# Late attention steps moved: query transposition at head 41, norm steps spread out, Silu at head 56 and behind the last exponential

## The chip, the cores and the metric

One core of one Trainium2 chip runs the kernel. The metric is the device time of one launch in microseconds, as the median of several runs. Engines in the text: PE is TensorE (PEld its weight loads), DVE is VectorE, ACT is ScalarE, POOL is GpSimd, SP is SyncE, which issues most of the DMAs.

## The reference

One layer of a decoder over a prompt of 1024 tokens and a decode batch of 8 x 8 tokens, width 1024, all in float32. What matters here, for the prompt:

```
h    = rms_norm(x);  z = h @ w_in            # u_val, u_gate, q, k, v, indexer inputs
u    = u_val * sigmoid(u_gate)
y    = depthwise_conv31(u) + b               # 512 channels
y    = silu(layer_norm(y) * g + b)           # over the 512 channels of a token
o    = softmax(mask_top256(q k^T / 8)) v     # 8 heads of 64, 4 key/value heads
x1   = x + concat(y, o) @ w_out
out  = x1 + ffn(rms_norm(x1))                # SwiGLU, 2816 wide
```

The decode tokens go through the same layer, with their keys and values in pages of a cache.

## The kernel before

The program is written by hand for each engine: an engine runs its own list of instructions in order, and semaphores (`wait_ge`, `then_inc`) join the lists. Wide products split their float32 operands into a high and a low part and use three matmuls. The stages follow each other: input projection, indexer and choice of keys, attention, output projection, feed-forward.

**The attention loop** runs over n = 0 to 63 (and four more steps to drain): n is a *head*, `n // 8` its query tile of 128 tokens (here called its *row*), `n % 8` the head proper. Row i has i + 1 key tiles. Each step of PE does `scores(n)`, then `turn(n - 2)` (transposes the weights of the head two back), then `values(n - 3)`. DVE's `mask_scores(n)` (line 2750) adds the mask and takes the maximum, ACT's `exps(n)` (line 2053) makes the exponentials, ACT and DVE copy the transposed weights out of PSUM (`take_weights`, lines 2061 and 2760). Score blocks alternate between two places in PSUM.

**Other work is hung into the steps of this loop,** each at a head number, in the same place of each engine's list:

- *Query tiles.* For row i + 1 PE transposes four blocks into a PSUM bank (`query_transposes`, line 1261), ACT copies them (`take_queries`, line 2045) and DVE subtracts to get the low part (`query_lows`, line 2766). For tiles 5 to 7 this is bank 7. Tile 6 is transposed at head 45 and tile 7 at head 53.
- *Outputs.* `output_transposes(i)` (line 1506) brings the finished row i to bank 7, three heads into the row after next; ACT and DVE take it (`take_outputs`, `lows`).
- *Decode attention* in four blocks: scores at heads 8, 24, 40, 56 (`SAMPLE_AT`), values at 16, 32, 47, 63 (`VALUES_AT`). The small parts of these use bank 7 as well. In a row with more than four key tiles PE does the decode scores first and the head's own `scores(n)` last, which wait for ACT's decode exponential (`sample_exp`, line 2089).
- *Convolution taps* on DVE (line 2457), spread over heads 2 to 44.
- *LayerNorm and swish of the convolution*, in three blocks k of 384, 384 and 320 tokens. For each there are three PE steps, `layer_norm_sum(3k)`, `(3k + 1)` and `(3k + 2)`, at the heads of `LN_AT` for k = 0 and 1, and in the output projection for k = 2. Mean: POOL adds the channels (`sum_columns`), a matmul with ones puts the mean in bank 7 (line 1526), DVE subtracts it (line 2793, one step later). Variance: ACT squares (line 2077), POOL adds, PE sums (line 1533), DVE writes the variance (line 2800), POOL raises it to -0.5 (line 1110). Scale: DVE makes three diagonal matrices of it (line 2806), PE spreads them over bank 7 (line 1541), DVE multiplies (line 2812), ACT applies Silu (line 2081).

Bank 7 is one buffer for all of these; who may write it next is set by waits that count the events of the earlier users (`qt_lo`, `mixa_hi`, `mixa_lo`, `spt_ready`, `so_ready`, `sot_ready`, `yc_ready`, `lnv_ready`, `yn_ready`). ACT needs another function table for Silu than for Exp; the loads are put in by the compiler.

Behind the loop PE starts the output projection; its first product is followed by output 7, the next three by the norm steps of block 2. POOL splits the weights of that projection in between.

Of the kernel before, what the change touches and what calls it, by code (L numbers as in the profile page):

```python
# [32 lines left out]
P = 128  # L33
# [120 lines left out]
LN_AT = (46, 49, 50, 54, 56, 58)  # L154
# [28 lines left out]
LOWS_AT = (7, 6, 6, 6, 7, 7, 7, 7, 7)  # L183
# [82 lines left out]
def decoder_program(nc, A, O):  # L266

    ctx = ExitStack()
    with ctx:
# [681 lines left out]
        def _(pool):  # L951
# [210 lines left out]
        def _(pe):  # L1162
# [81 lines left out]
            def query_transposes(i):  # L1244
# [249 lines left out]
            def output_transposes(i):  # L1494
                pe.wait_ge(o_ready, i + 1)
                pe.wait_ge(qt_lo, min(i + 2, S // P))
                n = NH * (i + 1) + 3
# [5 lines left out]
                if sum(v < NH * (i + 1) + 3 for v in LN_AT) // 3 > 0:  # L1503
                    pe.wait_ge(yn_ready, sum(v < NH * (i + 1) + 3 for v in LN_AT) // 3)
# [4 lines left out]
            def layer_norm_sum(v):  # L1509
# [69 lines left out]
            def sample_turn(pr):  # L1579
# [9 lines left out]
                pe.wait_ge(qt_lo, n // NH + 1)  # L1589
                if n // NH > 1:  # L1590
                    pe.wait_ge(mixa_hi, n // NH - 1)
                    pe.wait_ge(mixa_lo, n // NH - 1)
                pe.transpose(ps[0:SR, 7, 384:512], p_s[:, PAST:PAST + SR], ident).then_inc(spt_ps, 1)

            def sample_values(pr):
# [6 lines left out]
                pe.wait_ge(qt_lo, min(S // P, n // NH + 2))  # L1602
                pe.wait_ge(mixa_hi, n // NH)
                pe.wait_ge(mixa_lo, n // NH)
# [16 lines left out]
            for n in range(NA + 4):  # L1621
# [164 lines left out]
        def _(act):  # L1786
# [282 lines left out]
            def layer_norm_step(v):  # L2069
# [8 lines left out]
                elif v % 3 == 2:  # L2078
                    act.wait_ge(yn_ready, k + 1)
                    for ct in range(CT):  # L2080
                        ins = act.activation(y[:, ct, a:z], y[:, ct, a:z], ACT.Silu,
                                             bias=kf[:, K_LB + ct:K_LB + ct + 1], scale=kf[:, K_LG + ct:K_LG + ct + 1])
                    ins.then_inc(swish_done, 1)
# [41 lines left out]
            for n in range(NA + 4):  # L2125
                if n - 1 in SAMPLE_AT:
                    take_sample_weights(SAMPLE_AT.index(n - 1))
                if n >= 2 and n - 2 < NA:
                    take_weights(n - 2)
                if n in SAMPLE_AT:  # L2130
# [18 lines left out]
                if n == 6 or n % NH == 6 and 4 * NH < n < NA - NH:  # L2149
                    take_queries(n // NH + 1)  # L2150
# [4 lines left out]
                if n % NH == 4 and n > NH:  # L2155
                    take_outputs(n // NH - 1)
# [12 lines left out]
            layer_norm_step(8)  # L2169
# [158 lines left out]
        def _(dve):  # L2328
# [457 lines left out]
            def layer_norm_step(v):  # L2786
# [37 lines left out]
            weight = [n // NH + 1 if 2 <= n < CONV_HEADS and n % NH != LOWS_AT[n // NH] else 0 for n in range(NA)]  # L2824
# [31 lines left out]
            for n in range(NA + 4):  # L2856
# [19 lines left out]
                if n % NH == 6 and n in LN_AT:  # L2876
# [410 lines left out]
```

## Time and profile before

| | before |
|---|---|
| median of 3 runs | 1554.91 us (1554.4 to 1555.99) |
| profiled execution | 1559.25 us, span 1557.2 us, mean granted clock 0.975 |
| PE busy | 1455.7 us (93% of the span) |
| DVE busy | 1199.1 us (77%) |
| POOL busy | 790.4 us (51%) |
| ACT busy | 669.7 us (43%) |
| attention loop | about 460 to 699 us of the span |

Times in the text are microseconds from the start of the profiled span. The granted clock is that of TensorE, 1.00 for 2.4 GHz and 0.50 for 1.2 GHz. Busy time says what an engine could spare, not what holds the end; for that one looks, stage by stage, at which wait ends last.

### The profile page before, as it was taken

The page shows a single profiled execution, that of the slowest core. Times are in us where ns is not written, and L with a number is a line of the kernel's source. Part 1 is how long each engine was busy: PE and PEld are TensorE (multiplying, and loading weights), DVE is VectorE, ACT ScalarE, POOL GpSimd, SP SyncE. Part 2 cuts the span into 40 slices and gives each one's busy share as a digit, 9 for nine tenths or more (in the row PEclk, how much of TensorE's full clock was granted, in tenths as well). Part 3 has the DMA queues.
Part 4 walks back from the last instruction along what each step waited for, and adds up shares of the span by engine and source line. Part 5 has one row for each costly group of instructions (what it writes and reads, how often), then busy time and mean ns, then how long its engine had stood idle before and what let it go on. Part 6 is the DMA issues. An engine that isn't in the chain of part 4 may idle for free.

```text
span 1557.2 us, 30539 instructions
## 1 busy us (share of the span) xinstructions
PE 1455.7 (93%) x10161; PEld 1342.1 (86%) x10161; DVE 1199.1 (77%) x2253; ACT 669.7 (43%) x1263; POOL 790.4 (51%) x917
## 2 busy tenths in 40 slices
PE   4999998899986887799998999999999999999999
PEld 4998776637865776689998999999999999999999
DVE  7799979999986876464477777767889777677775
ACT  4200148856445654562144344344344444444442
POOL 4633211050258832026237666667678666776673
PEclk9999989999997999899999999999999999999999
DMA  7312100130154332114113322333322333332222
GB/s 218 89 29 97 54 20 15 28 95 2 56 183 114 116 116 82 33 52 168 55 35 110 108 88 81 95 99 101 99 87 81 117 98 113 101 107 96 81 81 71
DMA packets 97216, 135.01 MB, mean 87 GB/s; under 512 B 15233, under 2 KB 51329, under 8 KB 96991
## 3 DMA queue, kind: packets, MB, share of 16 engines
q1 hardware_dynamic: 95522, 133.00, 26.8%
q8 instruction: 50, 0.82, 0.2%
q10 hardware_dynamic: 1605, 0.87, 0.2%
q14 instruction: 39, 0.32, 0.1%
HBM read 121.17 MB, written 13.02 MB: 86 GB/s over the span
## 4 chain that ended last, share of the span: by engine, by line
PE 50%; POOL 16%; issue 15%; DVE 13%; ACT 4%; DMA 1%; POOLq 0%; DVEq 0%; ACTq 0%
POOL w_lo L1131 14%; PE ps L1170 14%; PE ps L1172 13%; PE ps L1171 13%; DVE mcnt L2578 2%; PE ps L1490 2%; PE ps L1478 2%; ACT rl L1912 1%; PE ps L1462 1%; PE ps L1612 1%; PE ps L1463 1%; DVE y L2457 1%; DVE acc L2519 1%; PE ps L1568 1%; DVE acc L2510 1%
## 5 line engine op out<-in xcount | busy, mean ns | idle before, releaser
L1170 PE MATMUL ps<-hi_t,w_hi 128*128 128x272 f32 (+4 forms) x1672 | 497.3, 297 | 2.9 <-POOL w_lo L1131 2.6
L1171 PE MATMUL ps<-lo_t,w_hi 128*128 128x272 f32 (+4 forms) x1672 | 495.5, 296 | 0.0
L1172 PE MATMUL ps<-hi_t,w_lo 128*128 128x272 f32 (+4 forms) x1672 | 495.2, 296 | 0.0
L1170 PEld LDWEIGHTS ps<-hi_t,w_hi 128*128 128x128 f32 (+1 forms) x1672 | 314.4, 188 | 5.0 <-POOL w_lo L1131 3.0
L1171 PEld LDWEIGHTS ps<-lo_t,w_hi 128*128 128x128 f32 (+1 forms) x1672 | 314.4, 188 | 0.6
L1172 PEld LDWEIGHTS ps<-hi_t,w_lo 128*128 128x128 f32 (+1 forms) x1672 | 314.4, 188 | 0.6
L1131 POOL TENSOR_TENSOR w_lo<-w_raw,w_hi 128x256 fp32r<-128x256 f32 x264 | 200.6, 780 | 152.3 <-ACT w_hi L2188 150.9
L1131 POOL TENSOR_TENSOR w_lo<-raw_up,w_hi 128x256 fp32r<-128x256 f32 x264 | 216.6, 841 | 112.7 <-ACT w_hi L2188 112.5
L1170 PE MATMUL ps<-f_hi,w_hi 128*128 128x272 f32 x704 | 205.6, 292 | 8.1 <-DVE x L3071 7.0
L1172 PE MATMUL ps<-f_hi,w_lo 128*128 128x272 f32 x704 | 203.6, 289 | 0.0
L1171 PE MATMUL ps<-f_lo,w_hi 128*128 128x272 f32 x704 | 203.1, 289 | 0.0
L3071 DVE TENSOR_TENSOR x<-x,ps 128x272 f32<-128x272 f32 x352 | 146.6, 433 | 62.8 <-PE ps L1172 62.8
L1170 PEld LDWEIGHTS ps<-f_hi,w_hi 128*128 128x128 f32 x704 | 133.0, 189 | 11.0 <-DVE x L3071 7.3
L975 POOL CAST w_hi<-w_raw 128x1024 fp32r<-128x1024 f32 x31 | 39.7, 1280 | 184.6 <-PE ps L1172 116.3
L1171 PEld LDWEIGHTS ps<-f_lo,w_hi 128*128 128x128 f32 x704 | 133.1, 189 | 0.0
L1172 PEld LDWEIGHTS ps<-f_hi,w_lo 128*128 128x128 f32 x704 | 132.8, 189 | 0.0
L2457 DVE SCALAR_TENSOR_TENSOR y_e<-u,kf,y_e 128x1024 f32<-128x1024 f32 x83 | 114.6, 1428 | 0.8
L2195 ACT ACTIVATE w_hi<-w_f 128x512 fp32r<-128x512 f32 x88 | 50.4, 620 | 130.8 <-PE ps L1172 128.2
L1131 POOL TENSOR_TENSOR w_lo<-s,w_hi 128x256 fp32r<-128x256 f32 x88 | 101.6, 1183 | 0.0
L1170 PE MATMUL ps<-w_hi,hi_t 128*128 128x512 f32 (+1 forms) x256 | 100.3, 392 | 0.0
L1171 PE MATMUL ps<-w_lo,hi_t 128*128 128x512 f32 (+1 forms) x256 | 99.7, 390 | 0.0
L1172 PE MATMUL ps<-w_hi,lo_t 128*128 128x512 f32 (+1 forms) x256 | 99.7, 390 | 0.0
(363 smaller groups left out, 2820.0 us busy)
## 6 DMA issues: line engine op xcount, KB each, us to landing
raw_up<-in_w_up SPq DMA_DIRECT2D x88, 256.0 KB, 3.0
w_raw<-in_w_gate SPq DMA_DIRECT2D x88, 256.0 KB, 2.6
w_f<-in_w_down SPq DMA_DIRECT2D x88, 256.0 KB, 2.7
w_raw<-in_w_in SPq DMA_DIRECT2D x16, 512.0 KB, 3.6
kt_b<-in_cache_kt SPq DMA_DIRECT2D x48, 128.0 KB, 2.4
v_b<-in_cache_v SPq DMA_DIRECT2D x48, 128.0 KB, 2.4
x<-in_x_t SPq DMA_DIRECT2D x8, 544.0 KB, 7.5
w_raw<-in_w_u SPq DMA_DIRECT2D x8, 512.0 KB, 3.7
```

Source lines behind the costliest of these rows:

```text
L975: pool.tensor_copy(w_hi[:, n % SLOTS, 0:w], w_raw[:, n % RAW, 0:w]).then_inc(split_hi, 1)
L1131: ins = pool.tensor_tensor(lo[:, c], src[:, c], hi[:, c].bitcast(F32), ALU.subtract)
L1170: pe.matmul(out, a_hi, b_hi, start=first, stop=False)
L1171: pe.matmul(out, a_hi, b_lo, start=False, stop=False)
L1172: return pe.matmul(out, a_lo, b_hi, start=False, stop=last)
L1462: pe.matmul(out, q_st[:, i % 2, 0, kh, j, :], k_st[:, 2 * pair + kh, a:a + w], start=True, stop=False)
L1478: mm = pe.transpose(ps[:, 4 + s // 4, (s % 4) * P:(s % 4 + 1) * P], sm[n % 3][:, s * P:(s + 1) * P], ident)
L1490: mm = pe.matmul(ps[:, 6, h * HD:(h + 1) * HD], pt[n % 2][:, s * P:(s + 1) * P], v_tok[:, s, (h // 2) * HD:(h // 2 + 1) * HD], start=(s == ...
L2195: act.activation(hi, down_raw(d % 2), ACT.Copy).then_inc(split_hi, 1)
L2457: dve.scalar_tensor_tensor(yp, up, w, yp, ALU.mult, ALU.add).then_inc(tap_done, 1)
L2578: ins = dve.tensor_scalar(count_place(k), work, s_mid[0:r, k:k + 1], None, ALU.is_lt, ALU.add, accum_out=s_cnt[0:r, k:k + 1])
L3071: dve.tensor_tensor(x1[:, m, c], x1[:, m, c], ps[:, DOWN_BANK[q], 0:BLK], ALU.add).then_inc(x1_added, 1)
```

## The change

The placement of the late steps is changed, and who makes the diagonals:

- Query tile 6 is transposed at head 41 instead of 45, and its low part taken by DVE at head 42, behind the taps of that head. Tile 7 stays at 53, its low part moves to head 55 from the end of head 54.
- The steps of the norm move from heads 46, 49, 50, 54, 56, 58 to 45, 48, 50, 56, 58, 59. Output 6 moves from head 59 to 60.
- The diagonals are made by POOL in one product, right behind its power; the factor C of it goes into DVE's variance (scaled by 1 / C^2). DVE no longer waits for POOL there.
- The Silu leaves the norm step: block 0's stands at head 56, behind `take_weights(54)` and ahead of the decode exponential; block 1's behind `exps(63)`; block 2's where it was. Block 1's square is taken first at head 57.
- The waits on bank 7 count by the two new tables.

```diff
-LN_AT = (46, 49, 50, 54, 56, 58)
+LN_AT = (45, 48, 50, 56, 58, 59)
+QUERIES_AT = {5: 1, 10: 2, 18: 3, 26: 4, 37: 5, 41: 6, 53: 7}
+OUTPUTS_AT = {11: 0, 19: 1, 27: 2, 35: 3, 43: 4, 51: 5, 60: 6}
...
-LOWS_AT = (7, 6, 6, 6, 7, 7, 7, 7, 7)
+LOWS_AT = (7, 6, 6, 6, 7, 2, 7, 7, 7)
...
+                pool.wait_ge(lnr_ready, k + 1)
+                if k == 1:
+                    pool.wait_ge(lnb_mm, k)
+                pool.tensor_tensor((lnd, lnd_2)[k // 2][:, :, :], ident.unsqueeze(1).broadcast_to([P, 3, P]),
+                                   lnr[:, 3 * k:3 * k + 3].unsqueeze(2).broadcast_to([P, 3, P]), ALU.mult
+                                   ).then_inc(lnd_ready, 1)
...
-                    pe.wait_ge(mixa_hi, i - 1)
-                    pe.wait_ge(mixa_lo, i - 1)
+                    at = [n for n, tile in QUERIES_AT.items() if tile == i][0]
+                    pe.wait_ge(mixa_hi, sum(n < at for n in OUTPUTS_AT))
+                    pe.wait_ge(mixa_lo, sum(n < at for n in OUTPUTS_AT))
+                    pe.wait_ge(spt_ready, 2 * sum(n + 1 <= at for n in SAMPLE_AT))
+                    pe.wait_ge(sot_ready, sum(n + 2 <= at for n in VALUES_AT))
...
-                pe.wait_ge(qt_lo, min(i + 2, S // P))
-                n = NH * (i + 1) + 3
+                n = min([n for n, tile in OUTPUTS_AT.items() if tile == i] + [NA + 3])
+                pe.wait_ge(qt_lo, i + 2 if i < 4 else 1 + sum(at < n for at in QUERIES_AT))
...
-                    pe.wait_ge(qt_lo, min(S // P, (n - 5) // NH + 2))
-                    pe.wait_ge(mixa_hi, (n - 3) // NH)
-                    pe.wait_ge(mixa_lo, (n - 3) // NH)
+                    pe.wait_ge(qt_lo, 1 + sum(at < n for at in QUERIES_AT))
+                    pe.wait_ge(mixa_hi, sum(at < n for at in OUTPUTS_AT) + (n > NA))
+                    pe.wait_ge(mixa_lo, sum(at < n for at in OUTPUTS_AT) + (n > NA))
...
-                if n == 5 or n % NH == 5 and 4 * NH < n < NA - NH or n in (10, 18, 26):
-                    query_transposes(n // NH + 1)
-                if n % NH == 3 and NH < n < NA:
-                    output_transposes(n // NH - 1)
+                if n in QUERIES_AT:
+                    query_transposes(QUERIES_AT[n])
+                if n in OUTPUTS_AT:
+                    output_transposes(OUTPUTS_AT[n])
...
+                if n - 1 == LN_AT[3]:
+                    layer_norm_step(3)
                 if n >= 2 and n - 2 < NA:
                     take_weights(n - 2)
+                if n == SAMPLE_AT[3]:
+                    swish(0)
                 if n in SAMPLE_AT:
...
-                if n - 1 in LN_AT:
+                if n - 1 in LN_AT and n - 1 != LN_AT[3]:
                     layer_norm_step(LN_AT.index(n - 1))
+                if n == NA - 1:
+                    swish(1)
...
             layer_norm_step(6)
-            layer_norm_step(8)
+            swish(2)
...
-                    dve.tensor_scalar(lnr[:, full], ps[:, 7, full], LN_EPS, None, ALU.add).then_inc(lnv_ready, 1)
-                    dve.wait_ge(lnr_ready, k + 1)
-                    if k == 1:
-                        dve.wait_ge(lnb_mm, k)
-                    for t in range(3 * k, 3 * k + 3):
-                        r = rows_of(t)
-                        ins = dve.tensor_scalar((lnd, lnd_2)[k // 2][0:r, t % 3, 0:r], ident[0:r, 0:r], lnr[0:r, t:t + 1], float(C),
-                                                ALU.mult, ALU.mult)
-                    ins.then_inc(lnd_ready, 1)
+                    dve.tensor_scalar(lnr[:, full], ps[:, 7, full], 1.0 / (C * C), LN_EPS / (C * C), ALU.mult, ALU.add
+                                      ).then_inc(lnv_ready, 1)
...
-                if n % NH == 5 and n > NH + 1:
-                    lows(n // NH - 1)
+                if n - 2 in OUTPUTS_AT:
+                    lows(OUTPUTS_AT[n - 2])
...
-                if n % NH == LOWS_AT[n // NH] and n < NA - NH and n - 1 not in LN_AT:
+                if n % NH == LOWS_AT[n // NH] and n < NA - NH and n // NH != 5:
                     query_lows(n // NH + 1)
...
-                if n % NH == 6 and n in LN_AT:
+                if n % NH == LOWS_AT[n // NH] and n // NH == 5:
                     query_lows(n // NH + 1)
```

The other waits on bank 7 (`sample_turn`, `sample_values`) are rewritten in the same way. `swish(k)` holds the four Silu activations that were the third part of ACT's `layer_norm_step`.

## Rows read from the trace of the kernel before

**Rows 1.** Windows, by stage: stretch, length, each engine's busy time, granted clock, DMA.

```profile
592.90:652.40 59.50, 44.77 (x348) 39.99 (x347) 30.60 (x59) 30.10 (x55) 9.38 (x7) 0.86 0.18 54
658.40:689.90 31.50, 29.04 (x223) 26.21 (x223) 20.87 (x36) 20.08 (x32) 7.11 (x8) 1.00 0.24 70
699.20:730.00 30.80, 29.23 (x162) 28.53 (x162) 11.36 (x21) 7.85 (x10) 18.59 (x23) 0.94 0.57 202
```

**Rows 2.** Timeline, head 46: start, duration, instruction, [idle before it, releaser].

```profile
598.22 2.40 ACT L2045 ACTIVATE lo_t<-ps 64x512 fp32r<-64x512 f32 x4
600.65 1.39 DVE L2766 TENSOR_TENSOR lo_t<-ps,lo_t 64x512 fp32r<-64x512 f32 x2 [3.26 <-ACT lo_t L2045]
602.36 1.62 PE L1526 MATMUL ps<-ysq,ones 128*128 128x384 f32 x2 [4.43 <-issue]
604.01 1.95 DVE L2793 TENSOR_TENSOR y<-y,ps 128x384 f32<-128x384 f32 x4 [1.98 <-PE ps L1526]
```

**Rows 3.** Chain that ended last, head 54: start, duration, what.

```profile
642.15 4.07 issue
```

**Rows 4.** Windows: ahead of head 46, and the low-clock stretches of heads 46 and 54.

```profile
577.00:599.50 22.50, 17.71 (x140) 16.45 (x140) 19.04 (x31) 13.32 (x26) 2.84 (x2) 1.00 0.35 100
599.80:606.70 6.90, 4.34 (x15) 3.58 (x15) 4.06 (x7) 0.93 (x3) 0.00 (x0) 0.51 0.42 124
644.20:651.00 6.80, 4.79 (x16) 3.92 (x16) 4.51 (x9) 0.42 (x2) 0.00 (x0) 0.50 0.01 2
```

**Rows 5.** Timeline of ACT, heads 51 and 52: Silu between two table loads.

```profile
628.75 1.28 ACT L2081 ACT_TABLE_LOAD   x1
630.04 2.50 ACT L2081 ACTIVATE y<-y,kf 128x384 f32<-128x384 f32 x4
633.04 1.28 ACT L2053 ACT_TABLE_LOAD   x1
```

**Rows 6.** Timeline, heads 49 and 50: DVE's diagonals and PE's use of them.

```profile
619.30 2.96 DVE L2806 TENSOR_SCALAR lnd<-kf,lnr 128x128 f32<-128x128 f32 x3 [0.99 <-POOL lnr L1110]
622.41 0.91 PE L1541 MATMUL ps<-lnd,ones 128*128 128x128 f32 x6 [1.33 <-DVE lnd L2806]
```

**Rows 7.** Timeline, heads 44 and 45: the last convolution tap, POOL's second column sum.

```profile
591.71 1.28 DVE L2457 SCALAR_TENSOR_TENSOR y<-u_a,kf,y 128x1024 f32<-128x1024 f32 x1
595.02 1.02 POOL L1093 TENSOR_TENSOR ysq<-ysq 128x384 f32<-128x384 f32 x1
```

**Rows 8.** Timeline of PE's weight loads: a step of row 5, a step of row 6.

```profile
595.02 0.19 PEld L1462 LDWEIGHTS ps<-hi_t,lo_t 128*128 128x128 f32 x1
596.37 1.42 PEld L1490 LDWEIGHTS ps<-v_tok,pt 128*128 128x128 f32 x12
...
623.04 0.19 PEld L1462 LDWEIGHTS ps<-hi_t,lo_t 128*128 128x128 f32 x1
...
624.75 1.64 PEld L1490 LDWEIGHTS ps<-v_tok,pt 128*128 128x128 f32 x14
```

**Rows 9.** Chain that ended last: decode values, variance, an output's transposition.

```profile
607.93 2.24 PE ps L1612 x72
617.31 0.80 PE ps L1533 x6
626.63 0.63 PE ps L1506 x4
```

**Rows 10.** Timeline, head 56: decode scores, copy of weights, the head's own scores.

```profile
652.41 0.16 PEld L1568 LDWEIGHTS ps<-late_k,q_blk 128*32 128x32 f32 x8
...
656.45 0.60 ACT L2061 ACTIVATE pt<-ps 128x512 f32<-128x512 f32 x1 [2.60 <-PE ps L1478]
...
658.42 0.19 PEld L1462 LDWEIGHTS ps<-hi_t,lo_t 128*128 128x128 f32 x1 [0.64 <-issue]
```

**Rows 11.** One line of POOL at the kernel's start: diagonals, ns minimum/median/maximum.

```profile
L991 POOL TENSOR_TENSOR diag<-kf,rs x3: 828/831/929, 16.9 to 39.2; 128x384 f32<-128x384 f32 x3
```

**Rows 12.** Timeline of ACT behind the last exponential: the copy of head 62.

```profile
693.25 0.60 ACT L2061 ACTIVATE pt<-ps 128x512 f32<-128x512 f32 x1 [3.27 <-PE ps L1478]
```

More of the change, by code:

```diff
@@ L1502, in output_transposes @@
                     pe.wait_ge(sot_ready, ended)
-                if sum(v < NH * (i + 1) + 3 for v in LN_AT) // 3 > 0:
-                    pe.wait_ge(yn_ready, sum(v < NH * (i + 1) + 3 for v in LN_AT) // 3)
+                if sum(v < n for v in LN_AT) // 3 > 0:
+                    pe.wait_ge(yn_ready, sum(v < n for v in LN_AT) // 3)
                 for j in range(4):
@@ L1588, in sample_turn @@
                 norm_taken(n + 1)
[L1589 to L1592, printed above, removed]
+                pe.wait_ge(qt_lo, 1 + sum(at <= n for at in QUERIES_AT))
+                if sum(at <= n for at in OUTPUTS_AT) > 0:
+                    pe.wait_ge(mixa_hi, sum(at <= n for at in OUTPUTS_AT))
+                    pe.wait_ge(mixa_lo, sum(at <= n for at in OUTPUTS_AT))
                 pe.transpose(ps[0:SR, 7, 384:512], p_s[:, PAST:PAST + SR], ident).then_inc(spt_ps, 1)
@@ L1601, in sample_values @@
                 norm_taken(VALUES_AT[pr])
-                pe.wait_ge(qt_lo, min(S // P, n // NH + 2))
-                pe.wait_ge(mixa_hi, n // NH)
-                pe.wait_ge(mixa_lo, n // NH)
+                pe.wait_ge(qt_lo, 1 + sum(at < VALUES_AT[pr] for at in QUERIES_AT))
+                pe.wait_ge(mixa_hi, sum(at < VALUES_AT[pr] for at in OUTPUTS_AT))
+                pe.wait_ge(mixa_lo, sum(at < VALUES_AT[pr] for at in OUTPUTS_AT))
                 for c in range(NPG + 1):
@@ L2077, in layer_norm_step, with swish @@
                     act.activation((ysq, ysq_2)[k // 2][:, :, 0:z - a], y[:, :, a:z], ACT.Square).then_inc(ysq_ready, 1)
[L2078 to L2083, printed above, removed]
+            def swish(k):
+                a, z = BLOCKS[k]
+                act.wait_ge(yn_ready, k + 1)
+                for ct in range(CT):
+                    ins = act.activation(y[:, ct, a:z], y[:, ct, a:z], ACT.Silu,
+                                         bias=kf[:, K_LB + ct:K_LB + ct + 1], scale=kf[:, K_LG + ct:K_LG + ct + 1])
+                ins.then_inc(swish_done, 1)
             def sample_exp(pr):
@@ L2148, in _ @@
                     take_queries(SAMPLE)
-                if n == 6 or n % NH == 6 and 4 * NH < n < NA - NH:
-                    take_queries(n // NH + 1)
+                if n - 1 in QUERIES_AT and QUERIES_AT[n - 1] not in (2, 3, 4):
+                    take_queries(QUERIES_AT[n - 1])
                 if n in (11, 19, 27):
@@ L2154, in _ @@
                     take_queries(n // NH + 1, (1,))
-                if n % NH == 4 and n > NH:
-                    take_outputs(n // NH - 1)
+                if n - 1 in OUTPUTS_AT:
+                    take_outputs(OUTPUTS_AT[n - 1])
                 if n == NA:
@@ L2797, in layer_norm_step @@
                     if k == len(BLOCKS) - 1:
-                        dve.tensor_scalar(lnr[0:SR, SAMPLE:NT], ps[0:SR, 7, SAMPLE:NT], LN_EPS, None, ALU.add)
+                        dve.tensor_scalar(lnr[0:SR, SAMPLE:NT], ps[0:SR, 7, SAMPLE:NT], 1.0 / (C * C), LN_EPS / (C * C),
+                                          ALU.mult, ALU.add)
                     full = slice(3 * k, min(3 * k + 3, SAMPLE))
-                    dve.tensor_scalar(lnr[:, full], ps[:, 7, full], LN_EPS, None, ALU.add).then_inc(lnv_ready, 1)
-                    dve.wait_ge(lnr_ready, k + 1)
-                    if k == 1:
-                        dve.wait_ge(lnb_mm, k)
-                    for t in range(3 * k, 3 * k + 3):
-                        r = rows_of(t)
-                        ins = dve.tensor_scalar((lnd, lnd_2)[k // 2][0:r, t % 3, 0:r], ident[0:r, 0:r], lnr[0:r, t:t + 1], float(C),
-                                                ALU.mult, ALU.mult)
-                    ins.then_inc(lnd_ready, 1)
+                    dve.tensor_scalar(lnr[:, full], ps[:, 7, full], 1.0 / (C * C), LN_EPS / (C * C), ALU.mult, ALU.add
+                                      ).then_inc(lnv_ready, 1)
                 else:
@@ L2823, in _ @@
             filled = 0
-            weight = [n // NH + 1 if 2 <= n < CONV_HEADS and n % NH != LOWS_AT[n // NH] else 0 for n in range(NA)]
+            weight = [n // NH + 1 if 2 <= n < CONV_HEADS and (n % NH != LOWS_AT[n // NH] or n // NH == 5) else 0
+                      for n in range(NA)]
             def sample_queries():
```

## Prediction, made before the changed kernel was run

> **What bounds the kernel now.** I read the windows by stage first, then the timeline of each late stall, then the chain. The change touches only heads 41 to 64 of the attention loop and the norm of the third block in the output projection behind it. Three stretches matter [rows 1]. From head 45 to the fourth decode score block, PE is busy for 44.77 of 59.50 us, and the mean granted clock is 0.86: stalls, and matmuls at the lower clock. The last row of heads, 658.4 to 689.9, has PE busy for 29.04 of 31.50 us at clock 1.00: little is left there. The output projection, from 699.2 on, is PE from end to end, so what the attention saves arrives at the end of the kernel. ACT, DVE and POOL are busy for half of the first stretch or less; they matter where PE waits for them in order.
>
> The stalls are in-order queues meeting at PSUM bank 7. In head 46 ACT copies query tile 6 (2.40 us), DVE subtracts, and only then may PE use bank 7 for the norm's mean: PE waits 4.43 us [rows 2]. The same pattern with tile 7 in head 54 costs 4.07 us [rows 3]. Both waits are followed by a stretch at clock 0.50 [rows 4]. At head 51 the Silu sits between two table loads in front of the next exponential: 628.75 to 634.32 (633.04 + 1.28), 5.6 us of ACT [rows 5]. At head 50 PE waits 1.33 us for three diagonals that DVE makes in 2.96 us, after a wait for POOL [rows 6].
>
> **The change, part by part.**
>
> *Query tile 6 at head 41.* Its loads go through SP in the same order as before and are not moved. Its PE work (four transposes, about 0.6 us), the 2.40 us of ACT and the 1.39 us of DVE [rows 2] move from head 46 into heads 41 and 42. DVE is nearly full there, with convolution taps back to back; the last starts at 591.71 [rows 7]. So the 1.39 us push the last tap and head 45 back by 1.4 to 1.7 us. Behind the waiting subtraction on DVE stands head 43's mask; the transposes of output 4, which share bank 7, now wait on PE in head 43 (about 2 us by the order of events), hidden since the heads are paced by DVE until head 44.
>
> *Mean of block 0 at head 45.* It no longer waits for a query tile, but for POOL's column sums. These start behind the last tap and end at 596.04 [rows 7]; 1.7 us later is 597.75. PE would get there at about 596, so a wait of some 1.9 us takes the place of the 4.43. The mean starts at 597.85 against 602.36. DVE's four subtractions stand ahead of mask 46, which so comes about 4.5 us later than before; from there on PE sets the pace.
>
> *Heads 46 to 55.* PE's work from the mean to the decode scores of head 56: ten heads, four of them in row 5 and six in row 6. A head takes 2.77 us in row 5 (595.02 to the end of the values loads, 596.37 + 1.42) and 3.35 us in row 6 (623.04 to 624.75 + 1.64) [rows 8]. That is 4 x 2.77 + 6 x 3.35 = 31.2. Beside them: scale 0.91 [rows 6], decode values 2.24, variance 0.80, one output transposition 0.63 [rows 9], and by likeness the mean 0.8, query tile 7 0.6, decode output 0.3: 6.3. Sum 37.5, so the decode scores could start at 635.4 instead of 652.41 [rows 10]: -17.0. The sides: the variance (head 48) and the scale (head 50) are now two heads apart, and the diagonals are one POOL product instead of 2.96 us of DVE; an equal product took 0.83 us [rows 11]. DVE only writes the variances and goes on to its mask. Cover for the diagonals is two heads, 6 us, against 0.9 + 0.8; without it, they would cost PE 1.7. ACT's square and POOL's sums between heads 46 and 48 (the sums 3 us, as behind the last tap) are covered by head 47 and the decode values. Tile 7 stays at head 53 with two heads before anyone needs it; ACT's 2.40 us there delay one exponential, behind decode scores. Bounds: no wait and no low clock, -17.0; if PE stays as busy with slow matmuls and latencies as it is now, 44.77 us [rows 1] instead of 37.5, -9.8. I take -15.5, as the rows of free-running heads are the nearer ones and one short stretch at the low clock remains likely.
>
> *Silu of block 0 at head 56.* It stands on ACT behind the copy of head 54's weights and ahead of the decode exponential. That copy starts at 656.45, takes 0.60, and the exponential starts at once; PE's scores of head 56 wait for it and start at 658.42 [rows 10]. So nothing hides the Silu: load 1.28, Silu 2.50, reload 1.28 [rows 5] = +5.1 us on the path. ACT's idle time just before (2.60 us) [rows 10] would be the cover, but comes ahead of that copy. Bounds: +2.5 if that idle time were used, +5.1. Queued behind it on ACT: the decode exponential, exponential 56 and the square of block 1.
>
> A page of the Trainium skill speaks against this step: "ScalarE: Activation LUTs", What ACT_TABLE_LOAD costs, puts a drain of about 1.38 us beside each load of 1.28. With it, head 56 would cost 7.8. The trace disagrees: at head 51 the Silu starts 1.29 us after its load does, with no room for a drain [rows 5].
>
> *Mean, variance and scale of block 1 at 56, 58, 59; output 6 at 60.* The mean adds 0.8 to PE's 29.04 us in the last row. One new wait: DVE's subtraction (1.95, as in head 46 [rows 2]) stands ahead of mask 57, and the last decode transpose needs bank 7 after it. By the order mask 56, weights copy, subtraction, PE waits about 1.6. PE had 2.46 us of waits in this stretch [rows 1], among them those of the Silu at head 60, which leaves. So 29.04 + 0.8 + 1.6 = 31.4 against 31.5: -0.1. But PE comes out of a wait of about 5.5 us at head 56. Waits of 4 us were each followed by some 4.5 us of work at clock 0.50 [rows 4]. Half of that is 2.2; a part lies beside DVE's waits: +1.9. Bounds 0 to +2.4. "TensorE: Matmul & The Clock Gate" of the Trainium skill, Part 1, says the same: low is the default and activity lifts it.
>
> *Silu of block 1 behind the last exponential.* ACT is idle for 3.27 us after it, while PE makes decode values [rows 12]. Load and Silu, 3.8, overrun that by 0.5; the copy of head 62's weights comes 0.5 late, but PE has head 61's values in front of it. +0.1 (0 to +0.6). No reload follows.
>
> *Block 2's norm.* POOL makes the diagonals, 0.83 us ahead of a weight split that PE needs some 20 us later; PE reads them behind a block of projection. Nothing.
>
> **Sum:** -15.5 + 5.1 - 0.1 + 1.9 + 0.1 = -8.5 us. The profiled execution took 1559.25 (span 1557.2), so it would be 1550.7 there; the median of the runs is 4.3 lower, 1554.9, and gives **1546.4**. Bounds: -17.0 + 5.1 - 0.1 + 0 + 0 = -12.0, and -9.8 + 5.1 - 0.1 + 2.4 + 0.6 = -1.8: 1542.9 to 1553.1. A gain over 0.2% (which is about what the measurement can tell from no change), 3.1 us, is below 1551.8.
>
> **Rivals.**
> - *Same: what heads 46 to 55 save is given back at 56.* Those heads stay at today's busy time (-9.8) since mask, exponential, transposition and values wait for each other when no other stall hides it, and head 56 costs 5.1 plus the low clock. For: mean 0.86 of clock in that stretch. Against: heads of row 6 that follow a stall take 3.35. 1553. Chance 0.15.
> - *Slower: PE stays at 1.2 GHz.* Many short waits (heads 43, 45, 48, 57) instead of two long ones could hold the clock at 0.50 through heads 46 to 55. Each microsecond of the 37.5 done at half speed adds one; from about 8.5 more on, the gain is gone. At 12, the time is 1558. For: the two low stretches. Against: from 577 to 599.5 PE is busy for about 80% of the time, with waits throughout, and the clock is 1.00 [rows 4]. Chance 0.09.
> - *More: the Silu at 56 finds cover,* since ACT gets to that copy earlier: 2.6 less, 1543.8. Chance 0.06.
> - *The drain of the table loads exists at head 56:* 2.8 more, 1549.2. Chance 0.03.
>
> **Chances.** The forecast 0.67, between 1543.5 and 1551; rivals 0.15, 0.09, 0.06, 0.03. Faster 0.67 + 0.06 + 0.03 = 0.76, same 0.15, slower 0.09. The range for 8 in 10 takes in both bounds: 1542.7 to 1552.7.
>
> **What would show it.** Right: the mean at head 45 starts at about 598, released by POOL; heads 47 to 55 are 2.8 to 3.5 apart; the decode scores start near 637; head 56's scores wait 5 us more for ACT with two loads between; the low clock follows; the last row takes 31 to 34 us; copy 62 is at most 0.6 late. Wrong: heads of row 6 above 4 us apart, low clock in heads 46 to 55, PE waiting for POOL's diagonals, or a Silu behind the last exponential that delays the output projection.

## The result, and the profile after

The changed kernel takes **1541.07 us** (median of 4 runs, 1539.67 to 1542.65), the kernel before on the same chip 1555.41 (1554.4 to 1555.99): ratio 0.9904 with a 95% interval of 0.9892 to 0.9916, 14.3 us less. The forecast was 1546.4. The sign was right; the gain is 5.8 us larger than the forecast's 8.5, and the time lies 1.6 us below the range.

The profiled execution took 1542.65 with a span of 1540.9. The page's busy times:

```profile
PE 1450.6 (94%) x10161; PEld 1337.6 (87%) x10161; DVE 1189.9 (77%) x2244; ACT 667.5 (43%) x1261; POOL 798.6 (52%) x920
```

Windows of the first two stages of [rows 1] and, below, two low-clock stretches as in [rows 4]; same columns (stretch, length, busy time of PE, PEld, DVE, ACT and POOL, granted clock, DMA share, GB/s):

```profile
588.90:630.20 41.30, 39.22 (x353) 36.82 (x351) 24.74 (x50) 22.92 (x44) 10.14 (x8) 0.96 0.26 78
641.40:673.00 31.60, 31.19 (x222) 28.09 (x222) 20.24 (x37) 16.22 (x27) 10.73 (x11) 0.94 0.10 29
...
594.00:597.60 3.60, 3.60 (x16) 3.12 (x14) 2.89 (x7) 0.33 (x1) 0.00 (x0) 0.53 0.78 222
638.50:645.50 7.00, 4.02 (x9) 2.92 (x10) 1.94 (x4) 3.36 (x5) 0.00 (x0) 0.51 0.51 151
```

The first stage shrank from 59.50 to 41.30 us. PE now works in it for 39.2 us, not 44.8 at a lower clock, and stands still for 2.1 us instead of 14.7. The last row took as long as before (31.60 against 31.50), but with more busy time, part of it at 0.51.

The timeline around head 45, which answers to [rows 2] and [rows 7], and around heads 48 to 50, which answers to [rows 6]:

```profile
579.96 2.40 ACT L2056 ACTIVATE lo_t<-ps 64x512 fp32r<-64x512 f32 x4
582.47 1.39 DVE L2786 TENSOR_TENSOR lo_t<-ps,lo_t 64x512 fp32r<-64x512 f32 x2
...
592.45 0.99 POOL L1095 TENSOR_TENSOR ysq<-ysq 128x384 f32<-128x384 f32 x1
593.59 1.09 PE L1537 MATMUL ps<-ysq,ones 128*128 128x384 f32 x2 [2.08 <-POOL ysq L1095]
...
606.56 0.80 PE L1544 MATMUL ps<-ones,ysq 128*128 128x1 f32 x6
607.64 0.88 POOL L1112 TENSOR_TENSOR lnr<-lnr,half_neg 128x3 f32<-128x3 f32 x1 [4.50 <-DVE lnr L2821]
608.60 0.83 POOL L1117 TENSOR_TENSOR lnd<-kf,lnr 128x384 f32<-128x384 f32 x1
613.03 0.89 PE L1552 MATMUL ps<-lnd,ones 128*128 128x128 f32 x6
```

Tile 6's copy and low part are done 9.7 us ahead of the mean, which now waits 2.08 for POOL. POOL's diagonals are ready at 609.43; PE reads them at 613.03 without a wait. Head 56 on ACT, with PE's wait under it, and the Silu behind the last exponential; they answer to [rows 5], [rows 10] and [rows 12]:

```profile
634.35 0.60 ACT L2072 ACTIVATE pt<-ps 128x512 f32<-128x512 f32 x1 [2.89 <-PE ps L1489]
634.97 1.28 ACT L2095 ACT_TABLE_LOAD   x1
636.26 2.50 ACT L2095 ACTIVATE y<-y,kf 128x384 f32<-128x384 f32 x4
638.78 1.28 ACT L2103 ACT_TABLE_LOAD   x1
640.08 1.17 ACT L2103 ACTIVATE p_s<-ps,sst 128x1088 f32<-128x1088 f32 x1
641.48 0.77 PE L1473 MATMUL ps<-hi_t,lo_t 128*128 128x512 f32 x1 [5.66 <-ACT p_s L2103]
647.24 0.30 PE L1604 MATMUL ps<-kf,p_s 128*64 128x128 f32 x1 [0.33 <-DVE y L2813]
...
673.17 1.28 ACT L2095 ACT_TABLE_LOAD   x1
674.47 2.50 ACT L2095 ACTIVATE y<-y,kf 128x384 f32<-128x384 f32 x4
676.88 0.57 ACT L2072 ACTIVATE pt<-ps 128x512 f32<-128x512 f32 x1
```

**Where the 16.6 us between the two profiled executions lie,** by differences of starts in the two timelines, step by step as the prediction put them:

| step | before | after | change | forecast |
|---|---|---|---|---|
| up to the mask of head 40 | 575.84 | 571.85 | -4.0 | 0 |
| that mask to the mean of block 0 | 26.5 | 21.7 | -4.8 | -4.5 |
| mean to decode scores of head 56 | 50.1 | 36.8 | -13.3 | -11.0 |
| decode scores to scores of head 56 | 6.0 | 11.1 | +5.1 | +5.1 |
| last row, to the last decode values | 31.5 | 31.6 | +0.1 | +1.8 |
| decode values to out-projection | 9.3 | 9.3 | 0.0 | +0.1 |
| out-projection to the end | 858.0 | 858.5 | +0.5 | 0 |
| around the span | 2.05 | 1.75 | -0.3 | 0 |

The forecast's 15.5 for heads 46 to 55 is the second and third row together: -4.5 and 50.05 to 39.0 (37.5 of work and 1.5 in reserve). The two rows have to be read together for another reason: the mean stands behind head 46 before and behind head 45 after, so one head's work passes from the second row to the third. Counted to the scores of head 47, which both kernels have, the changed kernel is only 0.7 us ahead (26.7 behind the mask of head 40, against 27.4). The other 17.4 of the 18.1 come from there on: head 47 takes 2.8 us instead of 4.7, as the low clock over it is gone, and the waits of 1.25, 1.33, 1.62, 1.23 and 4.07 us at heads 49 to 54 of the kernel before are gone, and with them the low clock behind two of them.

### The profile page after: what moved, and what is told of

It is laid out like the page before. It is cut to its first block, busy times and chain, and to the rows that moved or that the text cites. A ratio compares the mean times of both kernels' runs of the same rounds, so it can differ in the third digit from the quotient of the medians.

```text
span 1540.9 us, 30534 instructions
## 1 busy us (share of the span) xinstructions
PE 1450.6 (94%) x10161; PEld 1337.6 (87%) x10161; DVE 1189.9 (77%) x2244; ACT 667.5 (43%) x1261; POOL 798.6 (52%) x920
## 4 chain that ended last, share of the span: by engine, by line
PE 60%; POOL 15%; issue 14%; DVE 6%; ACT 3%; DMA 1%; POOLq 0%; DVEq 0%; ACTq 0%; SPq 0%
PE ps L1178 16%; PE ps L1179 16%; PE ps L1180 16%; POOL w_lo L1139 14%; PE ps L1501 3%; PE ps L1489 2%; PE ps L1424 1%; PE ps L1435 1%; PE ps L1473 1%; DVE y L2477 1%; PE ps L1474 1%; ACT rl L1923 1%; PE ps L1579 1%; PE ps L1623 1%; DVE qi_tok L2539 1%
## 5 line engine op out<-in xcount | busy, mean ns | idle before, releaser
L2477 DVE SCALAR_TENSOR_TENSOR y_e<-u,kf,y_e 128x1024 f32<-128x1024 f32 x83 | 116.2, 1448 | 0.8
L981 POOL TENSOR_TENSOR w_lo<-w_raw,w_hi 128x256 fp32r<-128x256 f32 (+2 forms) x81 | 93.5, 1179 | 12.8 <-ACT w_hi L1841 10.3
```

What stands on the lines that cost most here:

```text
L981: ins = pool.tensor_tensor(w_lo[:, n % SLOTS, a:a + step], w_raw[:, n % RAW, a:a + step], w_hi[:, n % SLOTS, a:a + step].bitcast(F32), ALU ...
L2477: dve.scalar_tensor_tensor(yp, up, w, yp, ALU.mult, ALU.add).then_inc(tap_done, 1)
```

## Experiments

The theory (A): the change acts between head 41 and the out-projection only. The forecast fell short because the work of heads 46 to 55 and the last row were priced too high; what differs ahead of head 40 are low-clock stretches that lie elsewhere in each execution. Its rivals: the change shifts what goes before head 40; the Silus' new places carry the gain; POOL's diagonals carry it.

Stretches of all profiled executions, in us, from differences of starts as above. The last column, from the mask of head 40 to the first out-projection product, is called the section below; it holds the 9.3 us from the last decode values on, which are the same in every kernel:

| kernel | mask of 40 at | to mean | to decode scores | head 56 | last row | mask 40 to out-projection |
|---|---|---|---|---|---|---|
| before | 575.84 | 26.5 | 50.1 | 6.0 | 31.5 | 123.4 |
| before, again | 571.33 | 26.5 | 50.0 | 6.0 | 31.5 | 123.3 |
| after | 571.85 | 21.7 | 36.8 | 11.1 | 31.6 | 110.5 |
| after, again | 578.10 | 21.8 | 36.8 | 11.1 | 31.6 | 110.6 |
| before, Silus moved | 575.28 | 26.6 | 48.5 | 11.1 | 31.9 | 127.4 |
| after, Silus back | 575.62 | 21.7 | 38.1 | 6.0 | 32.1 | 107.3 |
| after, DVE's diagonals | 576.58 | 21.7 | 40.7 | 11.1 | 32.3 | 115.1 |
| after, tile 6 back | 575.64 | 26.6 | 35.9 | 11.1 | 31.7 | 114.6 |
| after, block 1's mean back | 569.87 | 21.7 | 43.7 | 11.1 | 30.4 | 116.2 |
| after, no Silu of block 0 | 574.06 | 21.7 | 35.4 | 6.0 | 30.7 | 103.1 |
| after, PE kept busy | 570.93 | 21.7 | 35.4 | 12.7 | 31.0 | 110.1 |
| after, Silu ahead of copy | 573.30 | 21.7 | 35.4 | 8.1 | 32.1 | 106.6 |
| after, both Silus behind | 573.18 | 21.7 | 36.8 | 6.0 | 30.7 | 104.5 |

**Both kernels once more** (no edit).

> The changed kernel once more, for a second profile. Question: the changed kernel's profile reached the mask of head 40 4.0 us earlier than the profile of before (571.85 against 575.84), ahead of every moved step; the low clock at head 32 (538.25 to 548.75) was missing. Theory A (these low stretches fall differently in each execution, and the change has no part in them): the mask of head 40 starts anywhere between 571.5 and 576.5 here, the stretch from that mask to the first out-projection product takes 110.5 us again (within 0.7), and the time is 1541 within 1.5. Theory B (the change shifts what goes before head 40 by itself): the mask of head 40 starts at 571.9 within 0.5 again, and no low clock lies between 535 and 560.

> The kernel before once more, for a second profile. Theory A (low stretches ahead of head 40 fall differently in each execution): the mask of head 40 starts anywhere between 571.5 and 576.5, and the stretch from there to the first out-projection product takes 123.4 us again (within 0.7), so that the changed kernel's 110.5 make 12.8 us of gain in that stretch whatever goes before. Theory B (the change itself saves the 4.0 us ahead of head 40): the mask of head 40 starts at 575.8 within 0.5 and the low clock at 538 to 549 is there again.

The changed kernel took 1542.38 this time, the kernel before 1555.91 on the same chip: ratio 0.9908 (0.9891 to 0.9924), 13.5 us less. Ten more runs of the kernel before gave 1556.12, ratio 1.0000 (0.9986 to 1.0014). The mask of head 40 in the second timelines, of before and of after (575.84 and 571.85 in the first):

```profile
571.33 1.02 DVE L2750 CUSTOM_DVE_ANT_0 sm<-ps,mneg,hk 128x768 f32<-128x768 f32 x1 [2.42 <-PE ps L1463]
```

```profile
578.10 1.02 DVE L2770 CUSTOM_DVE_ANT_0 sm<-ps,mneg,hk 128x768 f32<-128x768 f32 x1 [3.09 <-PE ps L1474]
```

The start shifts by 4.5 us between two executions of the kernel before and by 6.3 between two of the one after. The two new starts lie outside the 571.5 to 576.5 that theory A named, by 0.2 and 1.6. Theory B is out: neither start is repeated within 0.5, the low clock at 538 to 549 is missing in the second profile of before, and one at 542 to 549 is there in the second of after. Over all profiles its mean is 574.2 with before's placement (3) and 573.9 with the new one or its variants (10): the change has no share ahead of head 40 that these can show. The low clock from 460.2 to 494.5 and 542.2 to 549.2 in the second profile of after shows one place where such time goes:

```profile
460.20:494.50 34.30, 22.41 (x102) 15.89 (x102) 19.89 (x59) 14.53 (x46) 23.84 (x47) 0.50 0.61 192
542.20:549.20 7.00, 6.94 (x76) 6.43 (x80) 4.06 (x7) 2.25 (x6) 6.21 (x11) 0.51 0.00 0
```

Behind head 40 each kernel repeats itself within 0.2 us: 123.3 and 110.6. The section's 12.8 holds; theory A stands there, though its bounds for the start of head 40 were too narrow.

**No Silu of block 0.**

```diff
                 if n == SAMPLE_AT[3]:
-                    swish(0)
+                    act.wait_ge(yn_ready, 1)
+                    act.sem_inc(swish_done, 1)
```

> The changed kernel without block 0's Silu (left out: the convolution output of the first 384 tokens stays without its activation). It measures what the Silu at head 56 costs and what the low clock behind it (638.5 to 645.5) costs. By the prediction's terms, 5.1 on the path and 1.9 for the clock: the stretch from the mask of head 40 to the first out-projection product shrinks from 110.6 to 103.6. Theory A (low clock and the wait for DVE's subtraction cover each other, so that only the 5.1 are lost): it shrinks by 5.1 to 5.6 to about 105.2, head 56 takes 6.0 from decode scores to its own scores, no low clock follows, and PE's wait ahead of the last decode transposition is longer than the 0.33 us of the changed kernel, about 1.5.

1533.3, ratio 0.9844 (0.9823 to 0.9865); -7.4 on the section, of which 5.1 at head 56 and 0.9 in the last row. So the Silu and the low clock behind it cost 6.0, between the two expectations (5.1 to 5.6, and 7.0); that the section comes near the 103.6 of the second is chance. The other 1.4 lie before head 56: here one low-clock stretch lies ahead of the mean (587.2 to 594.0), in the changed kernel a shorter one lies ahead of it (584.0 to 587.5) and another behind it (594.0 to 597.6). Windows of this kernel, before the mean and from it to the decode scores:

```profile
587.20:594.00 6.80, 6.61 (x30) 6.14 (x29) 6.20 (x10) 3.14 (x6) 1.24 (x1) 0.50 0.03 6
595.80:631.10 35.30, 35.27 (x331) 33.12 (x331) 21.43 (x44) 20.01 (x39) 7.33 (x6) 1.00 0.28 83
```

PE's whole work there is 35.3 us at clock 1.00, not 37.5. So the profiles of the new placement are of two sorts, told apart by the stretch from the mean to the decode scores: 36.8 with the low clock behind the mean (after twice, block 1's mean back, both Silus behind), 35.4 with it ahead (the others with the mean at 45); three of them (block 1's mean back, Silus back, DVE's diagonals) have the cost of their own edit on top. The mean itself starts 21.7 us behind the mask in both: it waits for POOL, 2.03 to 2.08 us in the one sort and at most 0.21 in the other, so slow matmuls ahead of it cost nothing. Sections are compared below as they are, and where the sort differs also within it. PE's starts show why it is 35.3: a step of row 6 is 3.15 (618.04 to 621.19), where [rows 8] was read as 3.35, and tile 7's transposition adds 0.39 (3.54 from 621.19 to 624.73), not its 0.61. The mean adds 0.43 (595.81 to 596.24) and the scale 0.64 (613.86 to 614.50), though their groups last 0.88 and 0.89.

```profile
595.81 0.88 PE L1537 MATMUL ps<-ysq,ones 128*128 128x384 f32 x2 [0.21 <-POOL ysq L1095]
596.24 0.69 PE L1473 MATMUL ps<-hi_t,lo_t 128*128 128x512 f32 x1
...
613.86 0.89 PE L1552 MATMUL ps<-lnd,ones 128*128 128x128 f32 x6
614.50 0.48 PE L1473 MATMUL ps<-hi_t,lo_t 128*128 128x512 f32 x1
...
618.04 0.47 PE L1473 MATMUL ps<-hi_t,lo_t 128*128 128x512 f32 x1
...
621.19 0.48 PE L1473 MATMUL ps<-hi_t,lo_t 128*128 128x512 f32 x1
...
624.37 0.61 PE L1272 MATMUL ps<-kf,q_ld 128*128 128x128 f32 x4
624.73 0.47 PE L1473 MATMUL ps<-hi_t,lo_t 128*128 128x512 f32 x1
...
631.15 1.06 PE L1579 MATMUL ps<-late_k,q_blk 128*32 128x512 f32 x8
```

**The Silus alone, on the kernel before.**

```diff
@@ ACT, heads @@
+                if n == SAMPLE_AT[3]:
+                    swish(0)
...
+                if n == NA - 1:
+                    swish(1)
```

> The kernel before with nothing changed but the two Silus: block 0 at head 56 between the copy of head 54's weights and the decode exponential, block 1 behind the last exponential. By the steps of the prediction: at head 56 it costs 1.28 + 2.50 + 1.28 = 5.1; at head 51 PE stood idle for 1.62 + 1.23 us around the Silu, and 1.7 us of clock were lost behind it, so 2.9 to 4.6 come back; at head 60 0 to 1. Together -0.5 to +2.2, and up to 2 more if the clock falls behind head 56: about 1556.5 (1554.9 to 1559.5). Rival, that the Silus' places carry the gain: 5 us or more faster than before, 1550 or less.

1557.15 against 1555.91, ratio 1.0003 (0.9994 to 1.0012): no gain. The profile, which is of the slowest of the ten runs, has a section longer by 4.1. Head 56 costs 11.12 instead of 6.0, and only 1.5 us come back ahead of it, as in this execution the low clock behind the mean lasts to 611.5 instead of 607: from the scores of head 47 to those of head 48 it takes 9.2 us instead of 6.9. From there to the decode scores 3.9 come back (38.4 against 42.3), within the 2.9 to 4.6 expected. The Silus' places don't carry the gain.

**The Silus back, in the kernel after.**

```diff
-                if n == SAMPLE_AT[3]:
-                    swish(0)
...
-                if n == NA - 1:
+                if n - 1 == LN_AT[2]:
+                    swish(0)
+                if n - 1 == LN_AT[5]:
                     swish(1)
```

> The changed kernel with both Silus back in their old places, block 0 behind the exponential of head 51 and block 1 behind that of head 60; all else as changed. By the steps: head 56 gives back 5.1 to 5.2, head 51 takes 2.9 to 4.6, head 60 0 to 1: -2.3 to +0.5 against the changed kernel, about 1540.2. Rival, that the Silus' places carry the gain: 5 us or more slower than the changed kernel, 1546 or more.

1537.9, ratio 0.9886 (0.9866 to 0.9906): it is the faster by the medians (its interval overlaps that of the changed kernel), and the section is 3.3 shorter. ACT at head 51, and PE's two waits there:

```profile
620.53 1.28 ACT L2095 ACT_TABLE_LOAD   x1
621.83 2.50 ACT L2095 ACTIVATE y<-y,kf 128x384 f32<-128x384 f32 x4
624.24 0.57 ACT L2072 ACTIVATE pt<-ps 128x512 f32<-128x512 f32 x1
624.83 1.28 ACT L2064 ACT_TABLE_LOAD   x1
...
624.91 0.95 PE L1489 MATMUL ps<-kf,sm 128*128 128x128 f32 x7 [1.11 <-issue]
628.68 0.63 PE L1272 MATMUL ps<-kf,q_ld 128*128 128x128 f32 x4 [1.30 <-ACT hi_t L2077]
```

The same 5 us of ACT make PE wait 2.4 here and 5.1 longer at head 56. As measured, the 3.3 lie beyond the 2.3 that the steps allowed; within its sort (a section of 109.2, 110.6 less 1.4) the gain is 1.9, inside them. So by the profiles moving the Silus is a loss within the change, which the times alone don't tell from none, and the rival falls a second time.

**DVE's diagonals back.**

```diff
-                pool.tensor_tensor((lnd, lnd_2)[k // 2][:, :, :], ident.unsqueeze(1).broadcast_to([P, 3, P]),
-                                   lnr[:, 3 * k:3 * k + 3].unsqueeze(2).broadcast_to([P, 3, P]), ALU.mult
-                                   ).then_inc(lnd_ready, 1)
...
+                    dve.wait_ge(lnr_ready, k + 1)
...
+                        ins = dve.tensor_scalar((lnd, lnd_2)[k // 2][0:r, t % 3, 0:r], ident[0:r, 0:r], lnr[0:r, t:t + 1], float(C),
+                                                ALU.mult, ALU.mult)
```

> The changed kernel with the diagonals made by DVE again, as before (three products behind POOL's power, 2.96 us), in all three blocks. By the steps: DVE is busy for 21 of 36 us between the mean and the decode scores, so its 3 us and a wait of about 1 for POOL make mask 50 late, half of it beside PE's work; at heads 58 and 59 the steps are one head apart, and PE waits 1 to 2 for them: 0 to +4 on the stretch of 110.6, about +1.5. Rival, that POOL's product carries the gain of heads 46 to 55: +6 or more.

1546.99, ratio 0.9929 (0.9901 to 0.9956); +4.5 on the section, mostly ahead of head 56. Timeline and a window:

```profile
611.88 2.98 DVE L2820 TENSOR_SCALAR lnd<-kf,lnr 128x128 f32<-128x128 f32 x3 [0.99 <-POOL lnr L1112]
616.41 0.96 PE L1483 MATMUL ps<-kf,sm 128*128 128x128 f32 x7 [1.92 <-DVE pt L2774]
```

```profile
617.20:624.20 7.00, 7.00 (x34) 6.71 (x32) 4.46 (x11) 2.17 (x6) 0.00 (x0) 0.51 0.01 2
```

It is not the scale that waits: the mask and the weights copy queued behind the diagonals on DVE are late, PE waits 1.92 for the copy, and PE then works without a pause at clock 0.51. The cost lies above the 0 to +4 named; within its sort (115.1 against 109.2) it is 6.0, the rival's number. POOL's diagonals don't carry the gain alone, but they are a main part of it, and not by PE's 1.33 of [rows 6].

**Tile 6 back at head 45.**

```diff
-LN_AT = (45, 48, 50, 56, 58, 59)
-QUERIES_AT = {5: 1, 10: 2, 18: 3, 26: 4, 37: 5, 41: 6, 53: 7}
+LN_AT = (46, 49, 50, 56, 58, 59)
+QUERIES_AT = {5: 1, 10: 2, 18: 3, 26: 4, 37: 5, 45: 6, 53: 7}
...
-LOWS_AT = (7, 6, 6, 6, 7, 2, 7, 7, 7)
+LOWS_AT = (7, 6, 6, 6, 7, 6, 7, 7, 7)
```

> The changed kernel with query tile 6 transposed at head 45 again, its low part at head 46, and the first norm steps at 46, 49, 50 as before; the rest as changed. By the steps: the wait of 4.4 ahead of the mean returns (the mean starts 26.5 behind the mask of head 40 instead of 21.8), +4.8; a low-clock stretch of 7 us behind it, +3.4 at most: +4.8 to +8.2 on the stretch of 110.6, so 115.4 to 118.8. Rival, that heads 47 to 55 catch up because DVE and ACT run ahead while PE waits: +2 or less.

1545.82, ratio 0.9921 (0.9897 to 0.9945); +4.0 on the section. The wait is back to the hundredth:

```profile
602.25 1.62 PE L1537 MATMUL ps<-ysq,ones 128*128 128x384 f32 x2 [4.43 <-issue]
```

The mean starts 4.85 later, but stands one head further back: the scores of head 47 come only 0.8 later (27.4 behind the mask, against 26.7). Head 47 then takes 4.7 us instead of 2.8 at the low clock (0.51 from 599.7 to 606.7), and the variance, at head 49 now behind the transposition of the decode output, waits 1.26 for ACT's copy of that. So 0.8, 1.9 and 1.4 are lost:

```profile
617.22 0.80 PE L1544 MATMUL ps<-ones,ysq 128*128 128x1 f32 x6 [1.26 <-ACT mix_s L2123]
```

The low end of what was expected is missed by 0.8, since the 4.8 counted work of that head as a loss.

**Block 1's mean back at head 54.**

```diff
-LN_AT = (45, 48, 50, 56, 58, 59)
+LN_AT = (45, 48, 50, 54, 58, 59)
...
-LOWS_AT = (7, 6, 6, 6, 7, 2, 7, 7, 7)
+LOWS_AT = (7, 6, 6, 6, 7, 2, 6, 7, 7)
```

> The changed kernel with the mean of block 1 at head 54 again, as before (tile 7's low part then at head 54); all else as changed. By the steps: PE waits at head 54 for ACT's copy and DVE's low part of query tile 7, 4.07 in the kernel before, and the low clock behind it cost 6.8 x 0.5 = 3.4; the mean's wait for the subtraction in the last row goes away, 0.7: +4 to +7.5 on the stretch of 110.6 between the mask of head 40 and the first out-projection product, about +6.5. Then the single steps add up: tile 6 with the mean at 45 brought 4.05, the diagonals 4.5, the Silus -3.2, and this one the remaining 7 of 12.75. Rival, that the wait at 54 was only the echo of the Silu at 51 and of the diagonals, which are gone: +2 or less.

1547.59, ratio 0.9954 (0.9938 to 0.9971); +5.7 on the section: +6.9 ahead of head 56, -1.2 in the last row.

```profile
625.43 2.40 ACT L2056 ACTIVATE lo_t<-ps 64x512 fp32r<-64x512 f32 x4
627.86 1.39 DVE L2786 TENSOR_TENSOR lo_t<-ps,lo_t 64x512 fp32r<-64x512 f32 x2 [3.21 <-ACT lo_t L2056]
629.57 1.62 PE L1537 MATMUL ps<-ysq,ones 128*128 128x384 f32 x2 [4.30 <-issue]
```

The wait of [rows 3] returns with Silu and diagonals elsewhere: it was no echo of them, and this move is the largest single part. The undone parts sum to 4.5 + 4.0 + 5.7 - 3.3 = 10.9 as measured, and with the first and last taken within their sort to 6.0 + 4.0 + 5.7 - 1.9 = 13.8, beside 12.8 for all together. The two sums lie on either side of it, so these parts can make up the gain. That none else has a share is not shown: the steps at heads 58 to 60 were not undone, and no run undoes two parts at once.

**PE kept busy at head 56.**

```diff
+                    if n == SAMPLE_AT[3]:
+                        pe.wait_ge(qt_lo, S // P)
+                        for r in range(9):
+                            pe.matmul(ps[:, 7, :], ident, kf[:, 0:512], start=True, stop=True)
```

> The changed kernel with nine products of 512 columns put into PE's wait of 5.66 us at head 56 (their result is overwritten and used by nobody), so that PE is busy while ACT loads tables and computes the Silu. Theory A after the runs without a Silu there (last row 30.7 instead of 31.6, no low clock behind head 56): the low clock comes from PE's idle time and costs 0.9 net, because the wait for DVE covers the rest: the low clock behind head 56 is gone, the last row takes 30.7, head 56 stays at 11.1. By the prediction's term the gain would be 1.9. Rival, that the 0.9 are DVE's or ACT's lateness and not the clock: the last row stays at 31.6.

```profile
634.00:640.70 6.70, 6.70 (x17) 2.87 (x17) 0.00 (x0) 4.98 (x7) 0.00 (x0) 1.00 0.81 244
640.70:647.70 7.00, 5.93 (x36) 4.52 (x35) 4.82 (x9) 2.70 (x5) 0.00 (x0) 1.00 0.00 1
```

The clock stays at 1.00 behind head 56, and the last row takes 31.0, -0.6. PE's two waits for DVE in that row are back, 0.38 and 0.70, where the changed kernel has only 0.33. The products overran the wait by 1.6 (head 56: 12.7, not the 11.1 expected), so the time says little (1540.92), and the row's first scores, right behind the last of them, are 0.3 slower; by that much the row misses the 30.7. The low clock there comes from PE's idle time and costs 0.6 to 0.9, not 1.9.

**Silu ahead of the copy at head 56.**

```diff
-                if n >= 2 and n - 2 < NA:
-                    take_weights(n - 2)
                 if n == SAMPLE_AT[3]:
                     swish(0)
+                if n >= 2 and n - 2 < NA:
+                    take_weights(n - 2)
```

> The changed kernel with block 0's Silu one place earlier on ACT at head 56, ahead of the copy of head 54's weights, where ACT is idle for 2.89 us. By the order of events: load and Silu start at about 631.5 on the changed kernel's clock, the copy follows, the second load ends near 637.1 and the decode exponential starts 2.9 earlier: head 56 takes 8.2 instead of 11.13, -2.9, and up to 0.9 more if the shorter wait leaves the clock high. Rival, that the copy of head 54's weights, now 0.9 later, is what PE waits for: -1 or less.

1539.45, ratio 0.9903 (0.9884 to 0.9922). Head 56 takes 8.1, -3.0 as expected; the low clock stays (0.51 from 637.5 to 644.5) and now lies over more of PE's work (5.97 us of the 7.00, not 4.02), and the last row takes 0.5 more. That the Silu's cover lay just ahead of that copy is shown.

**Both Silus behind the last exponential.**

```diff
-                if n == SAMPLE_AT[3]:
-                    swish(0)
...
                 if n == NA - 1:
-                    swish(1)
+                    swish(0)
                 if n == NA + 1:
+                    swish(1)
                     take_conv(1)
```

> The changed kernel with no Silu inside the heads: block 0's behind the last exponential, block 1's behind the copy of head 63's weights, ahead of its conversion. If nothing but ACT's place makes the Silu at head 56 cost 5.1, and the two Silus behind the loop have cover there (3.8 against 3.27 us of idle time, and 2.5 that only a later product needs): -4.6 to -5.6 against the changed kernel, about 1536, and the stretch from the mask of head 40 to the first out-projection product at 105.0 to 106.0. Rival, that the second Silu makes the projection wait: -2.5 or less, and PE shows a wait on ACT's conversion of the convolution.

**1536.46** (1535.95 to 1538.43), ratio 0.9865 (0.9845 to 0.9885): faster than both kernels, by 6.0 on the section, of it 5.1 at head 56 and 0.9 in the last row, and nothing is given back ahead of the out-projection. That is 0.4 more than named, since the low clock behind head 56 is gone as well. ACT behind the loop, and PE's waits in the last row without a stall ahead of it:

```profile
668.48 1.28 ACT L2095 ACT_TABLE_LOAD   x1
669.78 2.51 ACT L2095 ACTIVATE y<-y,kf 128x384 f32<-128x384 f32 x4
672.19 0.57 ACT L2072 ACTIVATE pt<-ps 128x512 f32<-128x512 f32 x1
...
677.02 2.51 ACT L2095 ACTIVATE y<-y,kf 128x384 f32<-128x384 f32 x4
```

```profile
640.80 1.06 PE L1598 MATMUL ps<-kf,p_s 128*128 128x128 f32 x8 [0.37 <-DVE pt L2779]
642.56 0.30 PE L1604 MATMUL ps<-kf,p_s 128*64 128x128 f32 x1 [0.69 <-DVE y L2812]
```

## Why the prediction was wrong, step by step

- **Heads 46 to 55: the step that failed most.** "Sum 37.5" took PE's work from durations of groups. Consecutive groups of PE overlap at their ends, so durations add up to more than the starts lie apart: 35.3 at clock 1.00 in the kernel without block 0's Silu. There the ten heads take 30.6 (forecast 31.2), and the steps hung between them 4.7 (forecast 6.3). The reserve of 1.5 for one short stretch at the low clock was met, partly by luck, as five of nine profiles have none there: 1.4 in both profiles of after (594.0, clock 0.53). So -13.3 stands where -11.0 did. And "no wait and no low clock, -17.0" was no bound: 18.1 was measured with a low clock in it.
- **Last row: a cost in part added twice.** The forecast set 1.6 for DVE's subtraction, 31.4 for the row with it, and 1.9 for the low clock. Without a stall the waits for DVE are 0.37 + 0.69, and the row takes 30.7; behind the stall PE's slow matmuls fill the wait (0.33 is left at the last decode transposition), and the row takes 31.6. So 0.7 of the miss lies in the row itself and 1.0 in the clock, most of it because wait and clock cover each other: +0.1, not +1.8.
- **The mean at head 45** was right: wait of 2.08 for POOL (forecast 1.9), -4.8 (forecast -4.5), both with the mean one head earlier than before.
- **Head 56** was right: 5.1 from 1.28 + 2.50 + 1.28. So is what the prediction said against a drain: the exponential starts 1.30 behind its load, and head 56 adds 11.13 - 6.01 = 5.12. The 1.38 that the Trainium skill, "ScalarE: Activation LUTs", What ACT_TABLE_LOAD costs, sets beside each load are not on the path here.
- **The Silu behind the last exponential**: 0.0 for +0.1. The copy comes 0.5 later than its data allow, but nobody waits for it.
- **Diagonals**: covered, as said, by two heads. What they brought was read from PE's 1.33; they also held up DVE's queue for a weights copy, which the experiment shows and the text did not name, though its sum over PE's work alone had it in.
- **Ahead of head 40**: nothing was forecast, and nothing shows in the spread of 569.9 to 578.1 in thirteen profiles. The 4.0 us by which the two first profiles differ there lie within it.
- **The range**: it was said to take in both bounds, but ended at 1552.7, below the upper one of 1553.1. It was missed at the other end, where -17.0 stood as the most that heads 46 to 55 could give.

These steps account for 2.3 + 1.7 + 0.3 (the mean) + 0.1 of the shortfall of 5.8. The time around the span adds 0.3. The remaining 1.1 stays open: the interval of the result is 3.7 us wide, the second measurement gave 13.5 us of gain instead of 14.3, and unprofiled runs of the changed kernel may have had the cheaper sort (35.4), which five of nine profiles with the mean at 45 show.

At head 56 the low clock follows PE's wait: PE idle for 5.66 us, 0.51 from 638.5 on; PE kept busy, 1.00. "TensorE: Matmul & The Clock Gate" of the Trainium skill, Part 1, has the clock low by default and lifted by activity, and the runs agree as to the direction; the price had to be read from the runs, since part of it lay beside another wait.

## What to carry to other kernels

For an engine that runs back to back, add the distances between starts, not durations: here 35.3 against 37.5. Where a stall is followed by slow work and by another wait, price the two together, as the later of both. A table switch belongs where its engine is idle and nobody queues behind it: the same Silu cost 5.1 at head 56, 2.1 one place earlier on ACT, 2.4 of waits at head 51, and nothing behind the last exponential.

## What the runs showed of the hardware that was not expected

- PE can be busy throughout and still at half speed for a while: 7.00 of 7.00 us at clock 0.51 behind a wait of 1.92 (DVE's diagonals). Behind the 2.08 at head 45 it was 0.53 for 3.6 us; behind the 0.37 and 0.69 in the last row of the kernel with both Silus behind, 1.00.
- The time between span and device time is 1.8 us where POOL makes the diagonals (eight kernels) and 2.1 where DVE does (before, before with the Silus moved, and after with DVE's diagonals, 2.05 to 2.11). Why, no run tells.
- A copy on ACT between the Silu and the next exponential needs no table load of its own (624.24, ahead of the load at 624.83).
